# Thirty-six groups of float32r products at sixteen places of the moving operand, behind the last real product

**Trace summary.** How to read it: one execution, slowest core, us unless ns; L and a number is a source line. 1 busy time by engine, 2 the same in 40 slices (tenths; PEclk the granted TensorE clock), 3 DMA queues, 4 the chain that set the end, 5 groups by cost and what they waited for, 6 DMA issues and landing times.

```text
span 3485.0 us, 46915 instructions
## 1 busy us (share of the span) xinstructions
PE 3435.7 (99%) x18494; PEld 2869.0 (82%) x18494; DVE 2166.1 (62%) x3570; ACT 1318.3 (38%) x1951; POOL 297.0 (9%) x376
## 2 busy tenths in 40 slices
PE   9999999999999999999999999999999999999998
PEld 7888967898888988895789888899988898588888
DVE  7555565656555655566676777788776557655444
ACT  4222453333222422246333523355523236643222
POOL 0000232001000100023100000012100001210000
PEclk9999999999999999999999999999999999999999
DMA  7544302434444344330243444345444311013221
GB/s 277 187 157 160 109 24 100 157 133 169 155 160 150 137 165 156 146 108 10 102 163 138 148 160 157 145 147 180 173 171 163 112 70 67 25 50 119 89 95 49
DMA packets 85562, 452.01 MB, mean 130 GB/s; under 512 B 10305, under 2 KB 12545, under 8 KB 48609
## 3 DMA queue, kind: packets, MB, share of 16 engines
q1 hardware_dynamic: 83168, 439.10, 34.2%
q0 software_dynamic: 2176, 9.92, 0.8%
HBM read 446.88 MB, written 2.10 MB: 129 GB/s over the span
## 4 chain that ended last, share of the span: by engine, by line
PE 89%; DVE 5%; ACT 3%; issue 1%; DMA 0%; POOL 0%; DVEq 0%; SPq 0%; ACTq 0%; POOLq 0%
PE ps L660 22%; PE ps L658 22%; PE ps L659 22%; PE ps L2774 2%; PE ps L2775 2%; PE ps L2776 2%; PE ps L3473 1%; PE ps L1035 1%; PE ps L1037 1%; ACT P L1855 1%; PE ps L1036 1%; PE ps L1772 1%; PE ps L1295 1%; PE ps L1297 1%; PE ps L1296 1%
## 5 line engine op out<-in xcount | busy, mean ns | idle before, releaser
L660 PE MATMUL ps<-nH,WL 128*128 128x512 f32 x2256 | 884.9, 392 | 0.0
L658 PE MATMUL ps<-nH,WH 128*128 128x512 f32 x2256 | 884.3, 392 | 0.4 <-ACT rot L3203 0.4
L659 PE MATMUL ps<-nL,WH 128*128 128x512 f32 x2256 | 883.1, 391 | 0.0
L564 DVE TENSOR_TENSOR WL<-raw,WH 128x2048 fp32r<-128x2048 f32 (+2 forms) x297 | 651.0, 2196 | 372.3 <-ACT WH L553 371.2
L553 ACT ACTIVATE WH<-raw 128x2048 fp32r<-128x2048 f32 (+2 forms) x299 | 543.3, 1822 | 574.4 <-PE ps L660 496.9
L658 PEld LDWEIGHTS ps<-nH,WH 128*128 128x128 f32 x2256 | 423.8, 188 | 95.2 <-issue 3.3
L659 PEld LDWEIGHTS ps<-nL,WH 128*128 128x128 f32 x2256 | 423.8, 188 | 93.7 <-issue 0.2
L660 PEld LDWEIGHTS ps<-nH,WL 128*128 128x128 f32 x2256 | 423.8, 188 | 91.5
L624 DVE SCALAR_TENSOR_TENSOR araw<-araw,cB 128x1024 f32<-128x1024 f32 x224 | 275.4, 1229 | 208.2 <-DMA araw<-in_ast 207.9
L658 PE MATMUL ps<-hH,WH 128*128 128x512 f32 x944 | 372.2, 394 | 1.0 <-DVE h L1262 1.0
L660 PE MATMUL ps<-hH,WL 128*128 128x512 f32 x944 | 371.3, 393 | 0.0
(11 more groups left out here) (452 smaller groups left out, 5919.6 us busy)
## 6 DMA issues: line engine op xcount, KB each, us to landing
raw<-in_wst SPq DMA_DIRECT2D x273, 1024.0 KB, 4.8
araw<-in_ast SPq DMA_DIRECT2D x225, 512.0 KB, 5.7
raw<-in_wst SPq DMA_DIRECT2D x18, 512.0 KB, 3.3
araw<-in_wst SPq DMA_DIRECT2D x9, 1024.0 KB, 4.8
row<-in_ast SPq DMA_DIRECT2D x15, 512.0 KB, 10.5
cw<-in_cw POOLq DMA_DIRECT2D x4, 1024.0 KB, 6.0
h<-in_xT SPq DMA_DIRECT2D x4, 512.0 KB, 5.5
raw<-in_wst SPq DMA_DIRECT2D x8, 256.0 KB, 2.7
```

Source lines behind the costliest of these rows:

```text
L564: dve.q.tensor_tensor(M.WL[k % NW][:, 0:n], M.raw[raw_use[k]][:, 0:n], M.WH[k % NW][:, 0:n].bitcast(F32), ALU.subtract).then_inc(*v_wlo.up(k))
L658: pe.q.matmul(to, hi[:, i, cc], xh, start=i == 0, stop=False)
L659: pe.q.matmul(to, hi[:, i, cc], xl, start=False, stop=False)
L660: t = pe.q.matmul(to, lo[:, i, cc], xh, start=False, stop=i == nk - 1)
```

**Old kernel.**

| what | number |
|---|---|
| median of 2 runs | 3485.19 us (3483.27 to 3487.12) |
| profiled execution, span | 3485.0 us |
| TensorE busy | 3435.7 us, 99% of the span |
| TensorE's share of the chain that ended last | 89% |
| granted TensorE clock, 17 to 20 us | 0.50 |
| granted TensorE clock, 20 to 23 us | 0.81 |
| granted TensorE clock, 26 to 30 us | 1.00 |
| granted TensorE clock, 3470 to 3475 us | 1.00 |
| granted TensorE clock, 3475 to 3478 us | 0.57 |
| TensorE busy between 3478 and 3485 us | 0.00 us |
| last VectorE instruction | 3481.65 us, 0.69 us long |

**Computes.**

```python
def sq_relu_mlp(h, w_in, w_out):
    return jnp.square(jax.nn.relu(h @ w_in)) @ w_out

def second_block(x, ...):
    for i in range(DEPTH):
        ...
        x = x + gt1 * rms_norm(y_lat, g_mix_post[i])
        m_lat = sq_relu_mlp(modulate(rms_norm(x, g_mlp_pre[i]), sh2, sc2), w_mlp_in[i], w_mlp_out[i])
        x = x + gt2 * rms_norm(m_lat, g_mlp_post[i])
        ...
    return x
```

**Change tried.**

`end_pe` is new and is called behind all else that TensorE does. It takes two PSUM banks, waits until each is free, and issues 40 float32 products of 128x128 by 128 columns, then 16 groups with 512 columns, 16 groups with 256, and 4 more with 512 in another order. A group is nine float32r products that accumulate in one bank, and then two float32 products. The moving operand of group `line` begins `16 * line` elements (64 bytes each step) past a multiple of 512 elements. One float32 product ends it. No other engine waits for any of this, and the output is not touched.

```diff
+        def end_pe(pe):
+
+            nh, nl = (x[:, :, :].rearrange("p a b -> p (a b)") for x in (lat.nH, lat.nL))
+            two = [take("end", x) for x in range(2)]
+            for b, free in two:
+                pe.wait_ge(*free)
+            to, aside = two[0][0], two[1][0]
+
+            def between():
+                for _ in range(2):
+                    pe.q.matmul(aside[:, 0:128], M.ones[:, :], M.ones[:, :], start=True, stop=True)
+
+            def nine(N, line, order=((0, 0), (0, 1), (1, 0))):
+                for i in range(9):
+                    w, x = order[i % 3]
+                    at = 512 * (i // 3) + 16 * line
+                    pe.q.matmul(to[:, 0:N], (M.WL[0] if w else M.WH[0])[:, 128 * (i // 3):128 * (i // 3) + 128],
+                                (nl if x else nh)[:, at:at + N], start=i == 0, stop=i == 8)
+                between()
+
+            for _ in range(20):
+                between()
+            for N in (512, 256):
+                for line in range(16):
+                    nine(N, line)
+            for line in range(0, 8, 2):
+                nine(512, line, ((0, 0), (1, 0), (0, 1)))
+            t = pe.q.matmul(aside[:, 0:128], M.ones[:, :], M.ones[:, :], start=True, stop=True)
+            t.then_inc(*mm.up("end", 1))
+
         def pe_program(pe):
...
             rest_pe(pe, attention2_pe(pe))
+            end_pe(pe)
```

**Forecast.** TensorE was taken to bound the kernel almost to the end, with all beyond 3485 us added. Opening to 3483.3, groups of 47.3 and 21.8 us reached 3552.4; close and allowance led to 3554 us, range 3550.5 to 3560.

**After the run.** Change in run time: +2.3%.

The kernel with the block took 3564.32 us, median of 2 runs (3561.03 to 3567.62), against 3485.19 us: a ratio of 1.0228, 95% interval 1.0199 to 1.0258. The forecast was 3554, with a range up to 3560. A later set of runs of the same kernel, beside the kernel before on one chip, gave 3560.34 us against 3484.8, a ratio of 1.0217 (1.0202 to 1.0232).

What follows compares the result with a forecast made beforehand.

Steps and rivals of the forecast that it cites:

- float32 products of 128 columns: In the block: each was priced at 0.112 us at full clock, from 28 in the earlier warm-up, and 0.22 us at half clock.
- spread until the block begins: TensorE's last spread, from 3475.70 us: its 256-column pair takes 0.93 us at half clock, so the block begins near 3476.6.
- opening, 40 float32 products: Start of the block: 20 products at half clock and 20 at full clock, 6.7 us, ending at 3483.3.
- 20 groups of 512 columns: In the block: nine products in 2.14 us plus two float32 products in 0.22, 2.36 us a group, 47.3 us in all.
- 16 groups of 256 columns: In the block: nine products at 0.118 us, 0.08 of entry and 0.22, 1.36 us a group, 21.8 us in all.
- last product, close, allowance for places: End of the program: last product, drain and close about 1 us, plus half a microsecond for untried places of the operand.
- the entry: At each group's start, behind float32 products: an added 0.08 us, counted in the 1.36 us of a 256-column group.
- The clock: In the opening: TensorE starts at half clock and rises some 5.3 us after becoming busy, at 3481.0 us.
- The hiding behind the old tail: After the last spread: VectorE's updates and last stores run to 3485.0, hiding the block's first 8 us or so.
- its way over the 2% line: Clock rising after all 40 products (2.2 us more) and some places slower (2 us more): 3558 us; slower by over 2%, 0.43.

**Why the prediction was wrong.**

**The main cause: a float32 product was priced at half its cost.** The forecast priced the block's float32 products of 128 columns from a warm-up loop in the kernel before. It took 28 rows of the trace for 28 products, 0.112 us each. That loop reads `for i in range(14)`, and its rows are counted x28: each float32 product is two rows. With one float32 product taken out behind each of the 36 groups (and 20 out of the opening), the stretch of the groups became 8.04 us shorter, 0.223 us per product. The block has 113 of them. It was 8.0 us longer in the profile than forecast (86.3 us from the start of the spread to the end, against 78.3). The terms, forecast and profile after:

| stretch | forecast us | profile us |
|---|---|---|
| spread until the block begins | 0.9 | 1.0 |
| opening, 40 float32 products | 6.7 | 9.87 |
| 20 groups of 512 columns | 47.3 | 50.6 |
| 16 groups of 256 columns | 21.8 | 24.1 |
| last product, close, allowance for places | 1.6 | 0.6 |

**The miss would have been larger without errors of the other sign.** At 0.223 us a product, with all else left as forecast, the sum comes out about 12.6 us higher: 4.4 us in the opening, 0.226 us behind each of the 36 groups, and 0.1 us for the last product. Of these, 2.5 us had been put in elsewhere by the entry (next paragraph), about 1.2 us by the clock, and about 1 us by the last line of the table. That the block was short by 8 us and not by 12.6 is luck.

**The entry of 0.08 us was not an entry.** The forecast added 0.08 us for the step from float32 to float32r, read from a longer first step (0.31 where 0.23 is usual). With the right price it is not needed: 9 x 0.23 + 2 x 0.223 is 2.52 us for a group of 512 columns, where 2.53 was measured, and 9 x 0.118 + 0.45 is 1.51 us for one of 256, as measured. With one float32 product behind each group instead of two, a group of 512 columns took 2.29 to 2.32 us, and 9 x 0.23 + 0.223 is 2.29. So the longer first step is best read as time of the last float32 product that shows in the next row. The two slips partly made up for each other, and a group of 512 columns was short by 0.17 us and not by 0.22.

**The same misreading where it did no harm.** The forecast took the x2 of the last spread for two products, one for each half of the positions. In the code it is one product of 256 columns, for the second half; the first half's began at 3452.16 us. The sums of squares ahead of it, counted x4, are two products of one column. The 1.87 us from which its time was scaled belong to one product of 512 columns, also counted x2. Rows stood on both sides of that ratio, so its 0.9 us held (1.0 measured).

**The clock: the mechanism was right and its time was off in the other direction.** The forecast had TensorE at half clock (1.2 GHz) after the sparse tail and at full clock (2.4 GHz) some us after it was busy again, and so it was. The forecast took 5.3 us from the start of the spread; the profile after shows 3.1 us, in these rows of its granted clock (columns: window in us, its length, TensorE busy and rows, clock, DMA share, GB/s):

```profile
3479.00:3480.00 1.00, 0.48 (x1) 0.63 0.00 0
3480.00:3481.00 1.00, 1.00 (x5) 0.50 0.00 0
3481.00:3482.00 1.00, 1.00 (x6) 0.50 0.00 0
3482.00:3483.00 1.00, 1.00 (x8) 0.67 0.00 0
3483.00:3484.00 1.00, 1.00 (x11) 1.00 0.78 262
```

Against the forecast that gave back about 1.2 us (2.1 us of the opening at half clock, where 4.4 had been taken). A second profile of the same kernel had 4.6 us (granted clock 0.83 from 3477 to 3478 us), the variant with float32r products between the groups 3.0, the opening alone 4.4, and the variant with half of the float32 products 6.1 us, so it is no constant. The 5.3 us were misread, too: in the kernel before, the granted clock is 0.92 from 21 to 22 us, which puts that rise at about 21.2 us, 4.7 us after the product at 16.48. The forecast had worked it out from 4.84 us of warm-up, of which 0.21 us were a wait of the next product. In two executions, the second of the changed kernel and the one with the opening alone, the clock fell only after the spread had begun, so the spread left TensorE after 0.5 us and not 1.0. The Trainium skill, in "TensorE: Matmul & The Clock Gate", section "Part 1: The HAM clock gate", describes a gate that passes half or all of the clock's pulses by how busy TensorE is; the rows agree with its two levels.

**The hiding behind the old tail was right.** The forecast let the block run beside the old tail, from the spread to the last stores, and added only what lies beyond. With the opening alone and no groups the program took 3487.42 us against 3484.8; its block ended 11.7 us after the spread began, and the old tail ends 9.3 us after it. All that comes later is added in full, as forecast.

**The sixteen places cost little.** The forecast leaned 0.5 us up for places of the moving operand that no row had tried, and its way over the 2% line gave them 2 us. Measured against the group of the same width at the first place, all 36 groups together took under 0.5 us more. The first three of the four groups in the other order (high by high, low by high, high by low) took 2.52, 2.55 and 2.51 us, no more than those in the first order.

**The rest is where the body ended, which was not forecast at all.** The medians stand 10.3 us above the forecast, and the block explains 8.0. Six profiled executions, in which everything ahead of the block is the same, began the spread between 3472.73 and 3479.52 us. The two of the changed kernel itself are the extremes. Most of that had already come apart in the first layer, where the first row of a spread (line 878) began at 389.1 us in one and at 382.8 us in the other. Between 50 and 300 us, where all products are float32r of 512 columns, the trace of the one that reached the spread last has 1073 rows and each of the other five has 1094, all at a granted clock of 1.00: a step of 0.233 us against 0.229. Why the products of one execution ran slower is open. Timed again with 4 runs, the changed kernel took 3560.34 us, 75.5 us above the kernel before, so the first figure of 79.1 us holds some us of chance. The range that ended at 3560 was too narrow on both counts, for it allowed for neither a mispriced product nor this drift.

**The side of the 2% line.** The forecast gave 1.97% and called it just inside. The block as measured adds 86.3 - 9.3 = 77.0 us, 2.2%, which is outside. The first two runs gave 1.0228 with an interval that reaches down to 1.0199; the four later ones gave 1.0217, with the whole interval (1.0202 to 1.0232) beyond the line.

**What to carry to other kernels.**

Before a loop's rows are turned into a price, set the row count of the profile beside the trip count of the code: a float32 product makes two rows here. Check a price against a second place where the instruction stands in another company, since an odd first step may belong to the product before it. When the forecast falls within a few us of a line, the drift between executions of one kernel belongs in the range: here up to 6.8 us in the body, and 13 runs of the kernel before lay between 3481.79 and 3494.05 us.

**What the runs showed of the hardware.**

A float32 product of 128x128 by 128 columns costs 0.223 us at full clock: 36 of them taken out from between the groups made that stretch 8.04 us shorter. The Trainium skill, in "FP8 and Floating Point Precision", section "TensorE Precision Notes", says that true FP32 takes four passes through the array. The trace has two rows for it, and the time agrees with the four: it is about that of one float32r product of 512 columns, 0.23 us.

A float32r product of 128 columns, with weights of its own, costs 0.110 us between the groups (72 of them in place of as many float32 products made that stretch 8.15 us shorter, 0.113 us each), and one of 256 columns 0.118, so halving the columns from 256 gained almost nothing; one of 512 columns costs 0.23. The Trainium skill, in "TensorE: Matmul & The Clock Gate", section "Back-to-back issue gap", says that the spacing is set by the weight load and the product together, which would fit a floor; no run here parts the two. The same section gives about 131 ns per product of 512 columns in a sustained stream. The measured step is 230 ns for float32r, and that decides for this kernel.

The place of the moving operand, in steps of 64 bytes, makes a small pattern that repeats in two executions to within 0.01 us: groups of 512 columns, with what stands behind them, take 2.51, 2.54, 2.55 and 2.51 us at the first four places, and 2.52, 2.54, 2.55 and 2.50 at the next four. It goes with the place and not with the order of the groups: in the last four groups, at the first, third, fifth and seventh place, the nine products took 2.07, 2.10, 2.07 and 2.10 us, and at these places earlier on 2.07, 2.11, 2.07 and 2.10. What makes it was not tried.
